# Prompt units in the pause of a one-core decoder step, the block branch inside the projection's tiles, idle transposes, and prompt loads in quarters

## The edit

It has six parts. The prompt rows are loaded in four quarters of columns instead of two halves, the first of them ahead of the gate weights. The steps of the block branch are put between the chunks of tiles 14 to 22 of the projection, in PSUM banks that the tiles don't use; the last four products of the branch stay behind tile 22. Behind tile 22, units 0 to 3 of the prompt run ahead of the first sample's keys (the last steps of unit 3 in round 0). Rounds 0 to 3 have four units each, rounds 4 to 7 three. The two window loads are issued ahead of the first sample's page loads. `keep_awake` makes transposes of the identity whose results nobody reads, at ten places.

```diff
@@ -115,11 +115,17 @@
 
 U = 2 * QT
 UNITS = R * U
+ALONE = 4
+
+def units_of(n):
+
+    return (ALONE + 4 * n, 4) if n < NB // 2 else (ALONE + 2 * NB + 3 * (n - NB // 2), 3)
 
...
@@ -495,9 +502,9 @@
         @block.sync
         def _(sp):
             def tokens(h):
-                cols = slice(h * D // 2, (h + 1) * D // 2)
+                cols = slice(h * D // 4, (h + 1) * D // 4)
                 sp.dma_start(xin[:, :, cols], x_prompt[0, :, cols].rearrange("(t p) d -> p t d", p=128)
-                             ).then_inc((dma_x, q["dma_x_high"])[h], 16)
+                             ).then_inc(dma_tokens[h], 16)
@@ -568,10 +575,11 @@
                     down(i, 1)
                     pages(3)
 
+                tokens(0)
+                sp.dma_start(xin_s[:], x_sample.rearrange("n q d -> (n q) d")).then_inc(dma_x, 16)
                 gate_up(0, 0)
-                sp.dma_start(xin_s[:], x_sample.rearrange("n q d -> (n q) d")).then_inc(dma_x, 16)
-                tokens(0)
-                tokens(1)
+                for h in range(1, 4):
+                    tokens(h)
                 gate_up(1, 0)
                 gate_up(0, 1)
@@ -694,11 +702,11 @@
 
                 page_loads(sp, pages[b], 0, (i * 2 + b) * NPG, cache_sel, q[f"dma_page{b}"])
 
-            sp.wait_ge(w_used[0], USES["proj"][0] + NT // 2 + 1)
-            sample_loads(0, 0)
             sp.wait_ge(q["gates_in_psum"], 2)
             window_load(0, 0)
             window_load(1, 0)
+            sp.wait_ge(w_used[0], USES["proj"][0] + NT // 2 + 1)
+            sample_loads(0, 0)
             sp.wait_ge(q["conv_ready"], 4)
             sample_loads(1, 0)
             with sp.Fori(1, NB // 2) as i:
@@ -894,10 +902,15 @@
                         between(k + 1)
                 return last
 
+            def keep_awake(times, bank):
+
+                for _ in range(times):
+                    nc.tensor.transpose(ps[:, bank, 0:128], ident[:], ident[:])
+
             def transposed(k):
 
-                if k == KC // 2:
-                    pe.wait_ge(q["dma_x_high"], 16)
+                if k and k % 2 == 0:
+                    pe.wait_ge(dma_tokens[k // 2], 16)
                 if k >= 3:
@@ -1139,12 +1152,16 @@
                     pe.wait_ge(permuted, GROUPS * GP // QUAD + ONE)
                     pe.wait_ge(sg_ready, FT + ONE)
                     hidden_cached(0, 0, 10)
+                if n == 1:
+                    keep_awake(7, 6)
                 pe.wait_ge(csum_step, (KC - 1) * (n + 1))
                 for h in range(2):
                     nc.tensor.matmul(ps[:, 2 + h, 0:HALF], mean_w[:], csum[n][:, h * HALF:(h + 1) * HALF],
                                      start=True, stop=True).then_inc(mean_ready, 1)
                 if last_hidden:
                     hidden_cached(0, 10, 26)
+                else:
+                    keep_awake(12, 6)
                 for h in range(2):
...
 
             pe.wait_ge(const_ready, 1)
+            keep_awake(17, 0)
             pe.wait_ge(dma_x, 32)
@@ -1265,13 +1283,15 @@
             pe.wait_ge(std_ready, 2)
             bank = (4, 2)
...
+                at = dict(middle)
                 s = j % 2
                 pe.wait_ge(w_lo[s], USES["proj"][s] + j // 2 + 1 + ONE)
                 if j >= 2:
                     pe.wait_ge(z_out[s], j // 2)
                 product(ps[:, bank[s]:bank[s] + 2, :], ghi[s], glo[s], xh, xl, KC, (norm_lo, 0) if j == 0 else None,
-                        None if middle is None else lambda c: middle() if c == 4 else None).then_inc(w_used[s], 1)
+                        lambda c: at[c]() if c in at else None).then_inc(w_used[s], 1)
 
...
-            project(6, first_rows)
+            def block_values_spread():
+                pe.wait_ge(q["gates_ready"], 1)
+                nc.tensor.matmul(ps[0:64, 7, 0:128], rep8[:].rearrange("p x b -> p (x b)"), vcp[:],
+                                 start=True, stop=True).then_inc(q["rep_in_psum"], 1)
+
+            def new_probs_turned():
+                pe.wait_ge(q["pnew_ready"], 1)
+                for k in range(4):
+                    last = nc.tensor.transpose(ps[0:NS, 1, k * 128:(k + 1) * 128], pnew[:, k, :], ident[:])
+                last.then_inc(q["pnewt_in_psum"], 1)
+
+            def block_scores():
+                pe.wait_ge(q["vbd_ready"], 1)
+                for g in range(G):
+                    for r in range(R):
+                        last = nc.tensor.matmul(ps[32 * r:32 * r + 32, 6 + g, :], kcp[:, g, :],
+                                                zr[:, r, 0:SEQ], start=True, stop=True)
+                last.then_inc(q["spt_in_psum"], 1)
+
+            def block_scores_turned():
+                pe.wait_ge(q["spt_by_act"], 1)
+                pe.wait_ge(q["spt_by_dve"], 1)
+                for g in range(G):
+                    for t in range(QT):
+                        last = nc.tensor.transpose(ps[:, 6 + g, t * 128:(t + 1) * 128], spt[:, g, t * 128:(t + 1) * 128],
+                                                   ident[:])
+                last.then_inc(q["sp_in_psum"], 1)
+
+            def block_probs_turned():
+                pe.wait_ge(q["pp_ready"], 1)
+                for t in range(QT):
+                    last = nc.tensor.transpose(ps[0:64, 6, t * 128:(t + 1) * 128], w_cmp[:, t * 64:(t + 1) * 64], ident[:])
+                last.then_inc(q["ptp_in_psum"], 1)
+
...
+            def sample_gates(ks):
+                if ks[0] == 0:
+                    pe.wait_ge(q["ptp_ready"], 1)
+                for k in ks:
+                    last = nc.tensor.matmul(ps[:, 6, k * NS:(k + 1) * NS], gate_sel[k // 8][:, k % 8, :],
+                                            zr[0:BR * NH, G0, SEQ:T], start=True, stop=True)
+                if ks[-1] == BR * R - 1:
+                    last.then_inc(q["gates_in_psum"], 1)
+
+            def sample_block_values():
+                for n in range(NB):
+                    last = nc.tensor.matmul(ps[32 * (n % 4):32 * (n % 4) + 32, 7, n // 4 * 128:(n // 4 + 1) * 128],
+                                            pct[:, n // 4, 32 * (n % 4):32 * (n % 4) + 32], vc_all[:, n, :],
+                                            start=True, stop=True)
+                last.then_inc(q["ocs_in_psum"], 1)
+
+            def new_values():
+                pe.wait_ge(q["op_ready"], 2)
+                pe.wait_ge(q["pnewt_ready"], 1)
+                for k in range(4):
+                    last = nc.tensor.matmul(ps[:, 5, k * 128:(k + 1) * 128], pnt[:, k, :],
+                                            kvtok[0:NS, QT, 3 + 2 * (k // 2), :], start=True, stop=True)
+                last.then_inc(q["onew_in_psum"], 1)
+
+            def block_outputs(rs, bank0):
+                for r in rs:
+                    last = nc.tensor.matmul(ps[:, bank0 + r % 2, :], vbd[:, r, :, :].rearrange("p g d -> p (g d)"),
+                                            ptp[:].rearrange("p t c -> p (t c)"), start=True, stop=True)
+                last.then_inc(q["op_in_psum"], 1)
+
...
+            project(6, (4, first_rows))
...
@@ -1296,70 +1384,25 @@
             sample_small_scores()
             project(11)
             importance()
-            project(12, gates_of_prompt)
-            project(13, selection_rows)
-            for j in range(14, 21):
-                project(j)
-            conv_rows()
+            project(12, (4, gates_of_prompt))
+            project(13, (4, selection_rows))
+            project(14, (2, after_tile_13), (7, block_scores))
+            project(15, (2, block_scores_turned))
+            project(16, (4, block_probs_turned))
+            for j in range(17, 20):
+                project(j, (4, lambda: sample_gates(range(4 * (j - 17), 4 * (j - 16)))))
+            project(20, (3, conv_rows))
             project(21)
-            project(22)
-
-
-            pe.wait_ge(q["gates_ready"], 1)
-            nc.tensor.matmul(ps[0:64, 7, 0:128], rep8[:].rearrange("p x b -> p (x b)"), vcp[:],
-                             start=True, stop=True).then_inc(q["rep_in_psum"], 1)
-            pe.wait_ge(z_out[1], NT // 2)
...
-            for k in range(BR * R):
...
-            last.then_inc(q["gates_in_psum"], 1)
-            pe.wait_ge(q["ctok_ready"], 1)
-            for n in range(NB):
...
-            for k in range(4):
...
-            pe.wait_ge(q["spt_by_act"], 1)
-            pe.wait_ge(q["spt_by_dve"], 1)
...
-            pe.wait_ge(z_out[0], NT // 2 + 1)
-            pe.wait_ge(q["pnewt_ready"], 1)
...
-            last.then_inc(q["onew_in_psum"], 1)
-
-            pe.wait_ge(q["pp_ready"], 1)
-            for t in range(QT):
...
-            pe.wait_ge(q["ptp_ready"], 1)
-            pe.wait_ge(q["vbd_ready"], 1)
-            pe.wait_ge(q["ocs_ready"], 1)
-            pe.wait_ge(q["onew_ready"], 1)
-            pe.wait_ge(q["gates_ready"], 2)
-            for r in range(R):
```

(244 more changed lines are left out.)

59 lines of the change are left out of this document (14 added, 45 removed).

## The computation

```python
yp = post_ln(yp, 0.5 * swiglu(yp, ffa_gate[l], ffa_up[l], ffa_down[l]), ln1_g[l], ln1_b[l])   # ys the same
mp = mix_prompt(yp, ...); ms = mix_sample(ys, paged caches, window and conv state, ...)
yp = post_ln(yp, mp, ln2_g[l], ln2_b[l])
yp = post_ln(yp, 0.5 * swiglu(yp, ffb_gate[l], ffb_up[l], ffb_down[l]), ln3_g[l], ln3_b[l])

def mix_prompt(h, ...):
    cb, cc, ch, q, kv_cmp, kv_sel, kv_win, gates = project(h, w_in, b_in)    # one projection
    z, conv_state = short_conv(cc * ch, zeros, w_conv)
    o_cmp, imp = cmp_attn(q, q_pos, compress(kv_cmp, cmp_w1, cmp_w2, cmp_pe))  # 8 blocks of 64: the block branch
    o_sel = sel_attn(q, ...)     # 8 blocks exist and 16 may be chosen: causal attention for the prompt
    o_win = win_prompt(q, kv_win)                                              # window 512: causal as well
    return concat([gates0 * o_cmp + gates1 * o_sel + gates2 * o_win, cb * z]) @ w_out

def post_ln(x, sub, g, b):
    return layer_norm(ALPHA * x + sub, g, b)
```

## Baseline

| | |
|---|---|
| time, median of 3 runs | 1323.26 us (1319.9 to 1324.09) |
| profiled execution: time, span | 1317.42 us, 1315.8 us |
| TensorE busy over the span | 1251.2 us (95%) |
| mean granted TensorE clock | 0.983 |
| 665 to 670 us: TensorE busy, clock | 2.85 us, 0.50 |
| 670 to 675 us: TensorE busy, clock | 4.23 us, 0.53 |
| 760 to 780 us (rounds): TensorE busy, clock, DMA | 19.02 us, 1.00, 237 GB/s |
| 840 to 850 us (behind the rounds): TensorE busy, clock | 6.51 us, 0.77 |
| 910 to 920 us (second norm): TensorE busy, clock | 6.26 us, 0.82 |
| 920 to 930 us: TensorE busy, clock | 8.27 us, 0.66 |

### Profiler output for the unedited kernel

How to read it: one execution, slowest core, us unless ns; L and a number is a source line. 1 busy time by engine, 2 the same in 40 slices (tenths; PEclk the granted TensorE clock), 3 DMA queues, 4 the chain that set the end, 5 groups by cost and what they waited for, 6 DMA issues and landing times.

```text
span 1315.8 us, 29508 instructions
## 1 busy us (share of the span) xinstructions
PE 1251.2 (95%) x11677; PEld 1144.2 (87%) x11677; DVE 767.0 (58%) x1295; ACT 606.1 (46%) x983; POOL 290.7 (22%) x287
## 2 busy tenths in 40 slices
PE   6989999999999989999989999897999999999995
PEld 5989999999999979989956666696989999999994
DVE  4655366546645675324556666756766666666657
ACT  4565157427735753232235655513744444444434
POOL 0000000000000002000053443100455555555531
PEclk9999999999999999999989999898999999999998
DMA  4788157417625632322185766133433333333211
GB/s 145 209 216 213 51 169 209 125 54 216 203 76 169 185 94 65 65 65 81 50 289 189 245 231 206 31 97 121 131 112 112 113 113 112 113 113 112 96 33 69
DMA packets 193333, 174.25 MB, mean 132 GB/s; under 512 B 22595, under 2 KB 183538, under 8 KB 192820
## 3 DMA queue, kind: packets, MB, share of 16 engines
q1 hardware_dynamic: 187060, 155.64, 39.2%
q0 software_dynamic: 6144, 16.79, 3.8%
HBM read 168.44 MB, written 8.10 MB: 134 GB/s over the span
## 4 chain that ended last, share of the span: by engine, by line
PE 84%; DVE 8%; issue 3%; ACT 3%; DMA 2%; SPq 1%; POOL 0%; POOLq 0%; DVEq 0%; ACTq 0%
PE ps L889 31%; PE ps L1070 16%; PE ps L945 9%; PE ps L1019 8%; PE ps L915 3%; PE ps L1409 2%; PE ps L1445 1%; PE ps L1425 1%; PE ps L1083 1%; DMA landing<-in_cache_cmp_kv_dram 1%; PE ps L1380 1%; PE ps L1494 1%; PE ps L1367 1%; PE ps L1031 1%; PE ps L1436 1%
## 5 line engine op out<-in xcount | busy, mean ns | idle before, releaser
L889 PE MATMUL ps<-xh,ghi 128*128 128x272 f32 x1168 | 244.7, 291 | 2.6 <-DVE glo L1989 1.6
L889 PE MATMUL ps<-xl,ghi 128*128 128x272 f32 x1168 | 242.0, 289 | 0.0
L889 PE MATMUL ps<-xh,glo 128*128 128x272 f32 x1168 | 241.5, 288 | 0.0
L2064 DVE SCALAR_TENSOR_TENSOR x<-ps,x 128x544 f32<-128x544 f32 x176 | 127.3, 723 | 122.7 <-PE ps L945 121.7
L889 PEld LDWEIGHTS ps<-xh,ghi 128*128 128x128 f32 x1168 | 183.4, 189 | 5.1 <-DVE glo L1989 2.1
L889 PEld LDWEIGHTS ps<-xl,ghi 128*128 128x128 f32 x1168 | 184.0, 189 | 0.0
L889 PEld LDWEIGHTS ps<-xh,glo 128*128 128x128 f32 x1168 | 183.8, 189 | 0.0
L1593 ACT ACTIVATE perm<-landing 128x1024 f32<-128x1024 f32 x64 | 135.9, 2123 | 26.2 <-DMA landing<-in_cache_cmp_kv_dram 26.0
L1989 DVE TENSOR_TENSOR glo<-graw,ghi 128x1024 fp32r<-128x1024 f32 x73 | 89.3, 1224 | 100.1 <-ACT ghi L1546 97.8
L482 POOL DMA_DIRECT2D page<-in_cache_sel_kv_dram x128 | 70.0, 548 | 218.7 <-issue 214.4
L803 POOL MEMSET qbd<- 128x256 f32 x1 | 0.3, 318 | 481.2 <-PE ps L928 481.2
(11 more groups left out here) (413 smaller groups left out, 2706.7 us busy)
## 6 DMA issues: line engine op xcount, KB each, us to landing
landing<-in_cache_cmp_kv_dram SPq DMA_DIRECT2D x256, 128.0 KB, 2.3
page<-in_cache_sel_kv_dram SPq DMA_DIRECT2D x128, 128.0 KB, 4.8
page<-in_cache_sel_kv_dram POOLq DMA_DIRECT2D x128, 128.0 KB, 5.1
graw<-in_ffa_gate_dram SPq DMA_DIRECT2D x22, 512.0 KB, 4.4
graw<-in_ffa_up_dram SPq DMA_DIRECT2D x22, 512.0 KB, 4.1
draw<-in_ffa_down_dram SPq DMA_DIRECT2D x88, 128.0 KB, 2.5
graw<-in_w_in_dram SPq DMA_DIRECT2D x44, 256.0 KB, 3.3
raw_gate<-in_ffb_gate_dram SPq DMA_DIRECT2D x11, 1024.0 KB, 5.2
```

Of the source, the lines that this page charges most:

```text
L889: last = nc.tensor.matmul(out[:, h, 0:HALF], a[:, k, :], b[:, k, h * HALF:(h + 1) * HALF], start=(k == 0 and a is hi and b is xhi), stop=( ...
L2064: dve.scalar_tensor_tensor(xt, ps[:, 4 + 2 * s:6 + 2 * s, 0:HALF], 0.5, xt, ALU.mult, ALU.add).then_inc(y_added[s], 1)
```

## A guess before measuring

It took TensorE to bound projection and rounds, and a chain of short steps the pause. +1.5 (projection and pause) - 8 (rounds) - 2.5 (start) - 4 (idle transposes) = -13 us, giving 1310 us, range 1300 to 1320 us.

## Timing with the edit

Faster: a run takes 0.73% less time than it did.

The kernel with the change took 1313.22 us (median of 6 runs, 1310.51 to 1315.18), the kernel before beside it 1322.6 us (6 runs, 1319.9 to 1326.57). The ratio is 0.9927, 95% interval 0.9904 to 0.9949: 9.6 us faster, with 6.7 to 12.7 us by the interval. 1310 us had been forecast, a gain of 13 us.

The account below looks back on a forecast made before the run.

Parts of the forecast that it names:

- The rounds: In the eight rounds: four units fewer, at up to 2.3 us of TensorE each, give back 8 us.
- Projection and pause: From the projection to the first keys: together they go from 20.6 to 22 us, 1.5 us longer.
- The first half of this step: In the projection's tiles: the block branch's moved steps still cost their time, making the projection about 8 us longer.
- The failed step: Behind the last tile: four block products and units 0 to 2, as a chain, make a new pause of 14 us.
- The window loads: Ahead of the first sample's page loads: the prediction has no term for issuing them first.
- The prompt loads: At the start: the 7.7 us wait for the first prompt half shrinks, saving 2.5 us.
- The idle transposes: At the second norm, projection and behind the rounds: 5 us saved, less 1 us for transposes in the way.
- The mis-sized term: At the slow matmuls of the second norm, projection and behind the rounds: 5 us saved by idle transposes.

## Looking back

### Why the prediction was right in its direction and too high in its gain

The time fell by 9.6 us where 13 us had been forecast. The main cause of the gain is the move of four prompt units out of the rounds and into a pause that TensorE would have spent waiting for data. With everything else of the change in place (but eight instead of sixteen idle transposes in the pause) and all units back in the rounds, the kernel took 1320.7 us, a ratio of 1.0000 (0.9983 to 1.0016) to the kernel before; with the units in the pause the ratio is 0.9927 (0.9904 to 0.9949). In both kernels the pause lasts 17 us. The units run alone in the old pause, with the block branch left there, were not tried.

- **The rounds, forecast 8 us shorter: right in the sum.** They lasted 161.6 us instead of 170.0 us, 8.4 us less. The forecast took 2.3 us for a unit, from busy times, and called this an upper bound. The four stretches that lost a unit got 2.6, 2.5, 1.1 and 2.9 us shorter, 2.3 us in the mean, and the first stretch got 0.8 us longer. So the bound held for the mean and not for a single unit: two units in the middle of the rounds gave more (18.0 us instead of 20.6 us a round), and the rest of their worth may be waiting that goes with them, which was not measured apart. 0.5 of the 2.9 us came with the idle transposes alone.
- **Projection and pause, forecast 1.5 us longer: they got 5.0 us longer.** The first half of this step was right: the block branch's steps inside the tiles made the projection 8.6 us longer (8 us forecast), as TensorE was busy there all the time. The failed step is the pause, forecast at 14 us by adding up the units' chain. It lasted 17.2 us. The forecast had looked only at the chain of waits, in which the loads never appeared, because the old pause, at 20.8 us, was longer than they were: in the kernel before the first sample's pages landed 17.6 us behind the last tile and its window 18.3 us. With the window loads issued first, the pages set a floor of 17 us: they can't start before the last tile has released its buffer, and with all units back in the rounds and little left to compute in the pause, TensorE stood idle for 11.3 us until the pages landed, 17.0 us behind the last tile. In the change the units' own chain ends at the same time, and without the idle transposes the chain of waits of the changed kernel goes through the page loads (7.39 us from the last issue to the landing at 684.77 us).
- **The window loads, which the forecast put at nothing.** In the old order they are a floor of their own, 18.3 to 21.2 us behind the last tile in three traces. An estimate from these is that the pause of the change would have been 1 to 4 us longer in that order; no run shows it.
- **So the block branch in the tiles costs more than it gives by itself.** It adds 8.6 us to the projection, and the pause, with the units back in the rounds, is only 3.8 us shorter. Its worth lies in the room that it makes for the units.
- **The prompt loads, forecast 2.5 us: at most 1 us.** The first transposes start at 6.0 us instead of 10.0 and 9.1 us, but the first down product came at 36.3 us, against 37.2 and 36.3 us in two traces of the kernel before, and at 37.3 us in the change without its idle transposes. The first tile needs the gate weights too. They now lie on the chain: they land at 8.5 us, their two splits end at 10.8 us and the low part of the prompt at 11.6 us. The forecast had moved the first link of the chain and not asked which comes next.
- **The idle transposes, forecast 4 us net: 2.5 us.** Taken out of the change they cost 2.5 us, and put alone into the kernel before they gave 2.6 us (ratio 0.9980, 0.9962 to 0.9999). They did what was forecast to the clock: from 920 to 930 us it is 0.93 with them and 0.67 without. The mis-sized term is what the clock is worth there. The 96 matmuls behind the second norm take 13.6 us with them and 15.1 us without, but from the second norm to the end the kernel needs 410.5 us with and 410.6 us without the transposes, since VectorE (busy for 9.76 us of 10) sets the pace of the norm and the stages behind it wait for VectorE and GpSimd. In the profiled executions the transposes show in the start (1.0 us), the pause (0.5), the rounds (1.4, nearly all where the first keys start: twelve transposes of pages take 1.46 us with them and 2.82 us without) and the output projection (0.6); the first feed-forward, 1.7 us longer in the execution with them, hides half of it.
- **The rest.** The stages above add up to the 4.0 us by which the two profiled executions differ, with 1.9 us lost in a first feed-forward that the change leaves alone. The medians differ by 9.4 us. The profiled executions of the kernel before lie at the quick end of its spread: 38 executions of it range from 1316.0 to 1327.2 us, and those with a mean granted clock up to 0.980 took 1325.9 us against 1318.6 us for those from 0.984 up. The change's six had 0.989 to 0.994. That its steadier clock makes up the remaining 5 us fits these numbers; it isn't shown, as no trace of a slow execution of the kernel before was taken.

The page "TensorE: Matmul & The Clock Gate" of the Trainium skill says in its Part 1 that the gate follows how busy the engine has been of late and that the same kernel meets it differently from run to run. The trace agrees with both: the clock stands at 0.50 at the end of those 11.3 idle us, and the mean clock of one unchanged kernel ran from 0.977 to 0.986.

### What to carry to other kernels

A pause on the chain has a second limit behind the first: before its compute chain is shortened, look up when the next stage's data can land, from the event that frees its buffer (here 17 us behind the last tile), issue the small loads that the stage also needs ahead of the large ones, and fill the pause up to that time with work from a stage that is bound by the same engine. Work put into a stage where the engine is always busy costs its full time (8.6 us here), so it pays only through what takes its old place. A clock held up by idle work is worth only the stretches in which that engine sets the pace.

### What the runs showed of the hardware that was not expected

Transposes before a wait can bring the high clock too early. At the start this has to be read from durations, as the clock column reads 1.00 up to the first level that the trace records, also where the kernel before needs 1.11 us for four transposes. In the change 17 idle transposes run from 2.1 to 6.0 us, and four transposes at 7.05 us take 0.66 us, close to what they take at the high clock (0.60 us). TensorE is then idle from 7.9 to 10.0 us for the second prompt quarter. The next four take 1.11 us, and the recorded clock is 0.50 from 10 to 15 us, when the first tile begins. TensorE in the first 17 us of the change, by line (start us, us, idle before and what ended it):

```profile
2.10 3.86 PE L908 MATMUL ps<-ident 128*128 128x128 f32 x17 [2.10 <-POOL ident L768]
6.04 0.91 PE L919 MATMUL ps<-ident,xin 128*128 128x128 f32 x4
...
7.05 0.66 PE L919 MATMUL ps<-ident,xin 128*128 128x128 f32 x4
...
10.03 1.11 PE L919 MATMUL ps<-ident,xin 128*128 128x128 f32 x4 [2.16 <-DMA xin<-in_x_prompt_dram]
```

At 17.95 us four take 0.60 us in the same view. In the kernel before, four took 1.11 us at 12.5 us, 0.91 us at 15.3 us and 0.60 us already at 17.2 us. With the transposes alone added to that kernel, its first down product came at 38.5 us instead of 36.3 or 37.2 us. Without them in the change it came at 37.3 us against 36.3 us, so there they did no harm; with the waits around them their worth at the start went either way by about a microsecond.
